# First channel tile of a convolution layer projected from the raw input, with the norm applied behind the product

**Profile.** How to read it: one execution, slowest core, us unless ns; L and a number is a source line. 1 busy time by engine, 2 the same in 40 slices (tenths; PEclk the granted TensorE clock), 3 DMA queues, 4 the chain that set the end, 5 groups by cost and what they waited for, 6 DMA issues and landing times.

```text
span 954.5 us, 19530 instructions
## 1 busy us (share of the span) xinstructions
PE 901.0 (94%) x7374; PEld 768.5 (81%) x7374; DVE 628.4 (66%) x1488; ACT 422.3 (44%) x813; POOL 383.6 (40%) x364
## 2 busy tenths in 40 slices
PE   4999999999999877999999999999979999999995
PEld 2999999999999727999989967999966666664574
DVE  4699999999999859531354042335479999974413
ACT  5545545454545268322232111124437888871102
POOL 2598888788878668201011000600054332200000
PEclk9999999999999978999999999999988999999998
DMA  9334553455335460225047400622137000315002
GB/s 375 110 115 117 156 170 111 114 153 175 111 113 149 125 255 1 94 84 226 1 174 174 96 0 11 264 89 66 47 111 253 2 2 2 111 58 210 1 1 94
DMA packets 43025, 107.88 MB, mean 113 GB/s; under 512 B 20674, under 2 KB 21730, under 8 KB 38530
## 3 DMA queue, kind: packets, MB, share of 16 engines
q1 hardware_dynamic: 42658, 106.20, 33.9%
q10 hardware_dynamic: 288, 0.54, 0.2%
HBM read 81.87 MB, written 12.17 MB: 99 GB/s over the span
## 4 chain that ended last, share of the span: by engine, by line
PE 86%; DVE 5%; POOL 3%; issue 2%; ACT 2%; DMA 0%; ACTq 0%; DVEq 0%
PE ps L612 56%; PE ps L1028 6%; PE ps L933 4%; PE ps L912 3%; POOL C L1904 3%; PE ps L809 3%; PE ps L635 2%; PE ps L903 2%; PE ps L904 2%; DVE C L1460 1%; PE ps L873 1%; PE ps L581 1%; PE ps L741 1%; PE ps L805 1%; PE ps L926 1%
## 5 line engine op out<-in xcount | busy, mean ns | idle before, releaser
L1403 DVE SCALAR_TENSOR_TENSOR ps<-VP,tapc,ps 128x512 f32<-128x512 f32 x245 | 184.4, 753 | 9.0 <-ACT ps L1155 4.0
L612 PE MATMUL ps<-Hh,ringAh 128*128 128x256 f32 (+1 forms) x768 | 161.3, 291 | 4.7 <-DVE Xl L1381 4.6
L612 PE MATMUL ps<-Hh,ringAl 128*128 128x256 f32 (+1 forms) x768 | 159.6, 289 | 0.0
L612 PE MATMUL ps<-Xl,ringAh 128*128 128x256 f32 (+1 forms) x768 | 158.3, 288 | 0.0
L1859 POOL TENSOR_TENSOR ringAl<-ringA,ringAh 128x1024 fp32r<-128x1024 f32 x48 | 114.6, 2402 | 59.5 <-ACT ringAh L1121 52.2
L612 PEld LDWEIGHTS ps<-Hh,ringAh 128*128 128x128 f32 x768 | 123.5, 190 | 17.8 <-issue 17.8
L612 PEld LDWEIGHTS ps<-Xl,ringAh 128*128 128x128 f32 x768 | 124.1, 189 | 0.0
L612 PEld LDWEIGHTS ps<-Hh,ringAl 128*128 128x128 f32 x768 | 123.4, 189 | 0.0
L1121 ACT ACTIVATE ringAh<-ringA 128x1024 fp32r<-128x1024 f32 x48 | 50.7, 1062 | 61.1 <-PE ps L612 58.8
L612 PE MATMUL ps<-Hh,ringEh 128*128 128x256 f32 x352 | 75.7, 297 | 2.1 <-DVE ringEl L1501 2.1
L612 PE MATMUL ps<-Hh,ringEl 128*128 128x256 f32 x352 | 74.4, 294 | 0.0
(11 more groups left out here) (267 smaller groups left out, 1958.7 us busy)
## 6 DMA issues: line engine op xcount, KB each, us to landing
ringA<-in_w_a SPq DMA_DIRECT2D x16, 1536.0 KB, 6.7
G<-VP SPq DMA_DIRECT2D x60, 256.0 KB, 4.8
ringE<-in_w_f SPq DMA_DIRECT2D x24, 512.0 KB, 3.7
ringC<-in_w_c SPq DMA_DIRECT2D x8, 1024.0 KB, 5.3
cache_cmp<-in_cache_cmp SPq DMA_DIRECT2D x32, 128.0 KB, 2.7
cache_sel<-in_cache_sel SPq DMA_DIRECT2D x16, 256.0 KB, 3.0
cache_win<-in_cache_win SPq DMA_DIRECT2D x1, 4096.0 KB, 14.8
out_win_s<-in_win_state SPq DMA_DIRECT2D x1, 4032.0 KB, 16.9
```

Source lines behind the costliest of these rows:

```text
L612: mm = nc.tensor.matmul(dst, w, x[:, cols], start=begins, stop=ends)
L1403: nc.vector.scalar_tensor_tensor(acc[:] if k == last else ps[:, 7], src, w, ps[:, 7], ALU.mult, ALU.add).then_inc(near_step, 1)
```

**Timings so far.**

| what | value |
|---|---|
| time, median of 3 (lowest to highest) | 955.56 us (954.02 to 957.03) |
| profiled execution: time, span | 956.26 us, 954.5 us |
| mean granted clock of TensorE | 0.975 |
| busy: PE, PEld, DVE, ACT, POOL | 94%, 81%, 66%, 44%, 40% |
| sums of squares of the first norm on TensorE | 8 blocks, two in about 0.71 us |
| spreading of the first norm on TensorE | 13.25 to 14.99 us |
| first projection matmul | 19.64 us |

**Computes.**

```python
def rms_norm(x, g):
    y = x * lax.rsqrt(jnp.mean(x * x, axis=-1, keepdims=True) + NORM_EPS)
    return y * g

def conv_mixer(h, buf, w_in, dw_w, dw_b, ln_g, ln_b, w_out):      # h = rms_norm(x, norm_g[0])
    a, gl, z = jnp.split(h @ w_in, 3, axis=-1)                    # 1024 -> 3 x 2048
    v = a * jax.nn.sigmoid(gl)
    vp = jnp.concatenate([buf, v], axis=1)
    c = depthwise_conv(vp, dw_w, width=31) + dw_b
    c = jax.nn.silu(layer_norm(c, ln_g, ln_b))
    return (c * jax.nn.silu(z)) @ w_out, vp[:, -30:]
```

**Change tried.** Tile 0 is projected from x times the gains (H0 high, L0 low), which need no norm. The weights of tile 0 are loaded in three parts, the first from ScalarE's queue, and ScalarE and VectorE split the first part. TensorE runs gate, linear product and z of tile 0 one after the other instead of gate and linear side by side; the sums of squares stand within the linear product, and the spreading within z. The squares are done by ScalarE behind the high halves. The gate and z of tile 0 are multiplied by the inverse root (RS0) before sigmoid and silu, the linear product by way of the sigmoid, which is multiplied by it once more. The scaled x, which tiles 1 to 15 read, is made behind this, and three of its eight low halves go to GpSimd.

```diff
--- before.py
+++ after.py
@@ -142,6 +142,10 @@
         C = at("C", [P, CT, T], G0)
         s = G1
         Z1 = at("Z1", [P, CT, T], s); s += CT * ROW
+        H0 = at("H0", [P, KT, T], G1, F32R)
+        L0 = at("L0", [P, KT, T], G1 + KT * ROW, F32R)
+        sq0 = at("sq0", [P, KT, T], G0)
+        RS0 = at("RS0", [P, T], G0 + (CT - 1) * ROW)
         ringA = at("ringA", [P, 2, 3, KT, P], s); RINGA = s
         ringAl = at("ringAl", [P, 2, 3, KT, P], s, F32R)
         s += 2 * 3 * KT * P * 4
...
@@ -413,13 +418,15 @@
         rows_kept = sem("rows_kept")
         out2s_done = sem("out2s_done")
         x2s_added = sem("x2s_added")
-        y_ready = sem("y_ready")
 
         k_first = (4, 5, 0, 1, 2, 3, 6, 7)
 
         def f_pair(n):
 
             return (n + 1) % 4
+
+        odd_low = (1, 5, 7)
+        even_low = (0, 2, 3, 4, 6)
 
         def first_of(i):
 
@@ -448,14 +455,15 @@
         def _(sp):
             for i in range(4):
                 sp.dma_start(X[:, 2 * i:2 * i + 2], io["x"][:, 2 * i:2 * i + 2]).then_inc(x_in[i], 16)
-            sp.dma_start(gains[:], io["gains"]).then_inc(gains_in, 16)
+            sp.dma_start(ringA[:, 0, 1], io["w_a"][0][:, 1]).then_inc(x_again, 16)
+            sp.dma_start(ringA[:, 0, 2], io["w_a"][0][:, 2]).then_inc(wA_in[0], 16)
 
             def load_wA(c, par, turn):
                 if turn is not None:
                     sp.wait_ge(z_done, c - 1)
                 sp.dma_start(ringA[:, par], io["w_a"][c]).then_inc(wA_in[par], 16)
 
-            load_wA(0, 0, None)
+            load_wA(1, 1, None)
             sp.dma_start(pages[:], io["pages"]).then_inc(pages_in, 16)
             sp.dma_start(taps[:], io["taps"]).then_inc(wrep_in, 16)
             for j in range(NCG):
@@ -464,7 +472,6 @@
                 sp.dma_start(wrep[:, j].rearrange("p t k -> p (t k)")[:, 0:n], windows(src, n)).then_inc(wrep_in, 16)
             src = io["ident"][0:32, 0:32]
             sp.dma_start(istack[:], bass.AP(src.tensor, src.offset, [list(src.ap[0]), [0, NSH], [1, 32]])).then_inc(wrep_in, 16)
-            load_wA(1, 1, None)
             sp.dma_start(VS[:], io["state"]).then_inc(wrep_in, 16)
             sp.dma_start(ident[:], io["ident"]).then_inc(consts_in, 16)
             sp.dma_start(lng[:], io["lng"]).then_inc(consts_in, 16)
...
@@ -590,20 +597,25 @@
                 return mm
 
             pe.wait_ge(ones_set, 1)
-            for k in range(KT):
-                pe.wait_ge(squared, k + 1)
-                add_up(7, sq[:, k % 2], k == 0, k == KT - 1).then_inc(sq_summed, 1)
-            pe.wait_ge(rstd_kept, 1)
-            for half in range(2):
-                for b in range(2):
-                    j = 2 * b + half
-                    mm = nc.tensor.matmul(ps[:, 6 + b, Q * half:Q * half + Q], ones[32 * j:32 * j + 1, :],
-                                          rstd4[32 * j:32 * j + 1, :], start=True, stop=True)
+            def add_first_squares(ks):
+
+                for k in ks:
+                    pe.wait_ge(squared, k + 1)
+                    add_up(7, sq0[:, k], k == 0, k == KT - 1).then_inc(sq_summed, 1)
+
+            def spread_first():
+
+                pe.wait_ge(rstd_kept, 1)
+                for half in range(2):
+                    for b in range(2):
+                        j = 2 * b + half
+                        mm = nc.tensor.matmul(ps[:, 6 + b, Q * half:Q * half + Q], ones[32 * j:32 * j + 1, :],
+                                              rstd4[32 * j:32 * j + 1, :], start=True, stop=True)
+                        if half == 0:
+                            mm.then_inc(half_spread, 1)
                     if half == 0:
-                        mm.then_inc(half_spread, 1)
-                if half == 0:
-                    pe.wait_ge(half_spread, 2)
-            mm.then_inc(rstd_ready, 1)
+                        pe.wait_ge(half_spread, 2)
+                mm.then_inc(rstd_ready, 1)
 
             def split_product(dst_of, wh, wl, xh, xl, first, last):
 
@@ -615,6 +627,12 @@
             def project(c, par, j, pair, done):
                 pe.wait_ge(wAl_ready, 3 * c + j + 1)
                 for k in range(KT):
+                    if isinstance(c, int) and c == 1 and j == 0:
+                        pe.wait_ge(h1h_ready, KT + k + 1)
+                        if k in odd_low:
+                            pe.wait_ge(first_scaled, odd_low.index(k) + 2)
+                        else:
+                            pe.wait_ge(h1l_ready, KT + even_low.index(k) + 1)
                     mm = split_product(halves(pair), ringAh[:, j, k, :], ringAl[:, par, j, k, :],
                                        Hh[:, k, :], Xl[:, k, :], k == 0, k == KT - 1)
                 mm.then_inc(done, 1)
@@ -649,17 +667,23 @@
                 project(c, par, 2, 2, z_done)
             def first_tile():
 
-                for k in range(KT):
-                    pe.wait_ge(h1h_ready, k + 1)
-                    pe.wait_ge(h1l_ready, k + 1)
-                    for j in range(2):
+                for j, done in enumerate((gate_done, lin_done, z_done)):
+                    for k in range(KT):
+                        if j == 0:
+                            pe.wait_ge(h1h_ready, k + 1)
+                            pe.wait_ge(h1l_ready, k + 1)
                         if k == 0:
                             pe.wait_ge(wAl_ready, j + 1)
                         mm = split_product(halves(j), ringAh[:, j, k, :], ringAl[:, 0, j, k, :],
-                                           Hh[:, k, :], Xl[:, k, :], k == 0, k == KT - 1)
+                                           H0[:, k, :], L0[:, k, :], k == 0, k == KT - 1)
                         if k == KT - 1:
-                            mm.then_inc(gate_done if j == 0 else lin_done, 1)
-                project(0, 0, 2, 2, z_done)
+                            mm.then_inc(done, 1)
+                        if j == 1 and k == 2:
+                            add_first_squares(range(0, 4))
+                        if j == 1 and k == 5:
+                            add_first_squares(range(4, KT))
+                        if j == 2 and k == 1:
+                            spread_first()
 
             first_tile()
             for c in range(1, CT):
@@ -1102,41 +1126,68 @@
 
         @block.scalar
         def _(act):
+            act.dma_start(ringA[:, 0, 0], io["w_a"][0][:, 0]).then_inc(gains_in, 16)
+            act.dma_start(gains[:], io["gains"]).then_inc(gains_in, 16)
+
+            def high_wA(par, j):
+                nc.scalar.activation(ringAh[:, j], ringA[:, par, j], ACT.Copy).then_inc(wAh_ready, 1)
+
+            def square_first(k):
+                nc.scalar.activation(sq0[:, k, :], X[:, k, :], ACT.Square).then_inc(squared, 1)
+
+            act.wait_ge(gains_in, 32)
             for k in range(KT):
                 act.wait_ge(x_in[k // 2], 16)
-                if k >= 2:
-                    act.wait_ge(sq_summed, k - 1)
-                nc.scalar.activation(sq[:, k % 2, :], X[:, k, :], ACT.Square).then_inc(squared, 1)
+                nc.scalar.activation(H0[:, k, :], X[:, k, :], ACT.Copy, scale=gains[:, 0, k:k + 1]).then_inc(h1h_ready, 1)
+                if k == 0:
+                    high_wA(0, 0)
+                if k == 5:
+                    act.wait_ge(x_again, 16)
+                    high_wA(0, 1)
+            for k in range(4):
+                square_first(k)
+            act.wait_ge(wA_in[0], 16)
+            high_wA(0, 2)
+            for k in range(4, KT):
+                square_first(k)
+            act.wait_ge(wA_in[1], 16)
+            act.wait_ge(gate_done, 1)
+            high_wA(1, 0)
             act.wait_ge(ones_set, 3)
 
             def root(n, cols=Q):
 
                 nc.scalar.activation(scrap[:, 0:1], one[:], ACT.Sqrt)
-                act.wait_ge(inv_var, n)
+                act.wait_ge(inv_var, 2 * n)
                 nc.scalar.activation(rstd4[:, 0:cols], rstd4[:, 0:cols], ACT.Sqrt).then_inc(rstd_kept, 1)
 
             root(1)
-
-            def high_wA(par, j):
-                nc.scalar.activation(ringAh[:, j], ringA[:, par, j], ACT.Copy).then_inc(wAh_ready, 1)
-
-            act.wait_ge(wA_in[0], 16)
-            for j in range(3):
-                high_wA(0, j)
+            act.wait_ge(rstd_ready, 1)
+            nc.scalar.activation(RS0[:].rearrange("p (b t) -> p b t", b=2), ps[:, 6:8, 0:2 * Q], ACT.Copy).then_inc(first_act, 1)
+            act.wait_ge(lin_done, 1)
+            high_wA(1, 1)
             for k in range(KT):
                 act.wait_ge(h_ready, k + 1)
                 nc.scalar.activation(Hh[:, k, :], X[:, k, :], ACT.Copy).then_inc(h1h_ready, 1)
+                if k == 0:
+                    act.wait_ge(first_scaled, 1)
+                    nc.scalar.activation(sig[:, 0, :], sig[:, 0, :], ACT.Sigmoid).then_inc(first_act, 1)
+                if k == 4:
+                    act.wait_ge(z_done, 1)
```

(89 more changed lines are left out.)

**Effect.** Run time went up by 0.59%.

The changed kernel takes 961.98 us (median of 4, 958.45 to 962.64) against 955.37 us (median of 4) of the kernel before: ratio 1.0059, 95% interval 1.0036 to 1.0083. It is slower by 6.6 us between the medians and by 5.6 us by the ratio, whose interval is 3.4 to 7.9 us.

A forecast was written before the change was run, and what follows sets the result against it. TensorE was taken to bound the convolution stage from 19.64 us; a late norm delays V, its windows and the first taps by 4.5 us, plus some clock: 955.6 + 4.7, say 960.3 us, 8 in 10 between 955.5 and 964.0.

The forecast's parts named there:

- this very path: Convolution stage: late norm makes V of tile 0 and its windows late, so TensorE waits and takes the taps 4.5 us later.
- a sum of 4.7 us: Whole kernel: 4.7 us added to 955.6, said as 960.3 us; the first taps' delay gave 4.5 of it.
- the delay of the first taps: Taps of tile 0 on TensorE: start near 51 instead of 46.47 us, 4.5 us later.
- the cost of the clock: TensorE's pause before the taps of tile 0: it may cost some clock too, with no size stated.
- the early start of TensorE wins nothing: TensorE's start near 9 instead of 19.64 us looks like 10 us won, but the norm then stands behind products.
- 44.6 for that end: End of tile 1's gate on TensorE: done near 44.6 us, then waiting for the windows of V.
- The norm near 29.4 us: Spreading of the norm: there near 29.4 us instead of 15, behind 108 matmuls, slow clock, sums and spread.
- its terms (9, 14, 2 and 4 us): Norm's path: start near 9, 108 matmuls 14 us, slow beginning clock over 2, sums and spread about 4.
- V done near 43: V of tile 0: done near 43 instead of 36.56 us, after about 11 us of VectorE work and 2 more.
- where 2 were put: VectorE's low halves behind the norm: held up while GpSimd works, about 2 us more.
- The windows, forecast for 51: Windows of V of tile 0: land near 51 us, by 4.23 + 4.9, less one issue, after V near 43.
- That the saturated stage carries the delay on: Convolution stage, bound by TensorE: the 4.5 us by which the first taps are late is carried to its end.

The follow-up runs named there:

- the norm 3.7 us earlier: Changed kernel with all eight sums of squares behind block 2 of tile 0's linear product and the norm's spreading behind its block 4; ratio 1.0033.

**Why the prediction was right, and where its sum was off.**

The change makes the kernel slower, 961.98 against 955.37 us. The main cause: h and V of the first tile come later. V was written from 41.67 us instead of 35.84, because the norm, which all but tile 0's products need, was moved behind 108 of tile 0's 144 matmuls and was spread at 29.98 instead of 15.0 us. TensorE, which fills the whole convolution stage, can't make that good, and the stage ends 5.4 us later. The prediction was 960.3 us by this very path, a sum of 4.7 us; its total is nearer than its terms, of which the delay of the first taps was too large by 0.9 and the cost of the clock too small by 1.7.

- That the early start of TensorE wins nothing was right. It began at 10.78 instead of 19.64 us. Of these 8.9 us the sums and the spreading, now within the projection, took 3.2, a pause for tile 0's sigmoid 3.4, and the 192 matmuls themselves 1.5 more than before (28.3 against 26.8 us), most of it by the clock that had fallen in that pause (the 48 matmuls behind it took 7.6 us, and 6.2 at the full clock). It was done with tile 1's gate at 45.65, before at 46.47: 0.8 us ahead, and then it waited 4.4 us for the windows of V. The prediction had 44.6 for that end, but its terms don't give it: the norm at 29.4 and the 84 matmuls left at 0.129 us make 40.2, and no term stands for the pause.
- The norm near 29.4 us was right at 29.98, by two errors against each other, and its terms (9, 14, 2 and 4 us) make 29.0 to 29.4. The projection began 1.8 us later than the forecast 9: the gains (12 KB, issued beside 2 MB of x) landed only at 7.66 us, which cost ScalarE 0.43 us, and the rest is what the forecast doesn't list, a load of the function table (1.28 us from block 0's landing at 5.97) and the high and low halves of x and of the weights, 3.1 us from 7.68 to the first matmul. Against that the sums and the spreading took 3.2 instead of 4 us at the full clock. The slow start (matmuls 0.227 us apart, though the profile reads a granted clock of 1.00 there) held for 2.9 us from the first matmul, and for 5.6 us in the kernel before; that was luck, since in two other executions with the same order of tile 0 the norm was there only at 30.5, with a slow start of 5.6 us.
- V done near 43 was 42.35. The low halves of h took 1.16, 0.82, 1.16, 1.18 and 0.71 us, so GpSimd's work beside them cost 1.5 us where 2 were put. The windows, forecast for 51, were there at 49.94, so the delay of the first taps was 3.6 us (50.08 against 46.47) where the sum had 4.5.
- The term that was too small is the clock. It was named (may cost some), and 0.2 us of the sum of 4.7 were left for it; it measured 1.9. Behind pauses of 3.4 and 4.4 us the taps of tile 0 took 1.93 instead of 0.99 us and the 144 matmuls behind them 19.41 instead of 18.48. With the pauses filled by idle matmuls that stretch was 2.1 us shorter at a granted clock of 1.00. Delay 3.6 and clock 1.9 are the 5.5 us at tile 1. The Trainium skill (TensorE: Matmul & The Clock Gate, What's actually happening) says that an idle TensorE falls to 1.2 GHz. The trace agrees: behind both pauses the granted clock read 0.50, and matmuls started 0.227 us apart instead of 0.126.
- That the saturated stage carries the delay on was right: 5.5 us at tile 1, 5.4 us at its end.

What the reasoning left out is that the windows are only one of the ways by which lateness reaches TensorE. With the taps of tile 0 put behind the linear product of tile 1 the wait for windows vanished, and TensorE waited 5.0 us for GpSimd's low half of the z weights instead; tile 1's taps came 0.5 us earlier.

And the norm's lateness is not the only lock, that is, not the only thing that V has to wait for: with squares, sums and root ahead of the projection again the norm was there at 15.7 us, and the kernel took 963.9 us, ratio 1.0083. There V of tile 0 started at 44.21. ScalarE's queue held h until the linear product of tile 0 was done at 33.05, and VectorE had taken up h only at 26.03, behind the low halves of x times the gains.

In the changed kernel the lock in ScalarE's queue lies not far below the norm: the norm 3.7 us earlier brought V only 1.8. The same edit brought the stage's end 1.6 us earlier; moving the high half of tile 1's linear weights, which waits for tile 0's linear product, out of h's way brought nothing alone; both together brought 3.8 us (346.05 against 349.86). These are marks of single executions. The times can't tell the three apart: their ratios are 1.0033, 1.0038 and 1.0040 against 1.0059, with intervals that overlap. Within these edits the norm is the later lock and the main cause, and the order of ScalarE's queue is the one below it. Not shown is that an early norm alone would bring V back to 35.84: no kernel had the norm at 15.7 us together with those weights moved out of h's way.

The Trainium skill (SBUF — State Buffer, Who interferes with whom) has it that a VectorE instruction with two inputs in SBUF contends with a GpSimd instruction that reads SBUF, over ports that are an exclusive lock. The trace agrees: a low half of h that takes 0.71 us alone took 2.49 and ended 0.6 us after GpSimd's instruction.

The medians grew by 6.6 us, the stage by 5.4. That is no contradiction, as the ratio's interval is 3.4 to 7.9 us; behind the stage dips of the granted clock move between executions, and whether the change makes them more frequent wasn't tried.

**What to carry to other kernels.**

Work moved ahead of a norm isn't won if everything else still waits for that norm: follow the first product that leaves the stage (here V of tile 0), not the engine that starts earlier. When an engine's first instruction moves 9 us forward, look where the next in-order queue waits for it. A wait for TensorE's product in ScalarE's queue, ahead of work that doesn't need it, undid an early norm here. Removing a wait shows its size only if nothing else ends at the same time; 4.4 us taken away were worth 0.5 at the next tile and 1.2 at the stage's end.

**What the runs showed of the hardware.**

- Behind a pause of 3.37 us TensorE went at the lower of its two levels (1.2 GHz, granted clock 0.50 from 38.02 to 40.91 us): two matmuls took 0.45 us, and 0.25 again once 2.9 us of matmuls had run. It fell once more in the pause of 4.43 us and read 0.50 for the 4.6 us of matmuls behind it.
- A load of 12 KB took 6.44 us to land while the 2.2 MB of x and 0.5 MB of weights were in flight; the first instruction that needed it waited 0.43 us for it.
- VectorE's low halves of h (two inputs in SBUF, 0.71 us alone) took 0.82 to 1.18 us in the changed kernel and 2.92 for the first one in the kernel before when they started beside a GpSimd instruction. Each of the five ended 0.58 or 0.59 us after that instruction, whenever it had started. A scaling of x, with one input in SBUF and one in PSUM, took its 0.77 us at 36.69 us, beside GpSimd's instruction from 36.14 to 37.96.
- A 128x32 copy on VectorE that takes 0.17 us took 2.27 us beside GpSimd's work in the changed kernel (56.78 us), off the path here.
